# Other column cuts for the five matmuls of a weight tile in a decoder step: 362/362/364 and 272/272 in place of 352/352/384 and 288/256

## The chip, the core and the metric

The kernel runs on one NeuronCore of a Trainium2 chip. A core has a tensor engine (TensorE, in the profile PE, its weight loads PEld), a vector engine (VectorE, DVE), a scalar engine (ScalarE, ACT), GpSimd (POOL) and a queueing engine (SyncE, SP), which run side by side and wait for each other by semaphores. Matmul results go to PSUM, eight banks of 512 fp32 columns; everything else on the chip lies in SBUF. The metric is the device time of one execution in microseconds.

## The reference

One inference step of a two-layer decoder trunk. The tokens are a prompt of 512 positions and 8 samples of 4 positions, 544 in all, with a model width of 1024. Each layer is

```python
def swiglu(x, w_gate, w_up, w_down):
    return (jax.nn.silu(x @ w_gate) * (x @ w_up)) @ w_down

x = x + 0.5 * swiglu(rms_norm(x, ffn1_norm[l]), *f1)
x = x + mixer(rms_norm(x, mix_norm[l]))
x = x + 0.5 * swiglu(rms_norm(x, ffn2_norm[l]), *f2)
```

with `w_gate` and `w_up` of 1024 x 2816 and `w_down` of 2816 x 1024. The mixer of layer 0 is sliding-window attention beside a spatial gate, that of layer 1 a short convolution beside latent attention over a paged cache. At the end stands one more RMSNorm. All is fp32. Four SwiGLU blocks are computed in all, and they are what the change touches.

## The kernel before

**Layout.** Features lie on the 128 partitions, tokens along the free dimension: `x` is 128 x 8 x 544 (DT = 8 feature tiles, T = 544 tokens). A weight matrix comes in *panels*, the columns for 128 output features: 8 tiles of 128 x 128 for gate and up, 11 tiles (FT) for the half of `w_down` that goes with one half (CHUNKS = 2) of the hidden features.

**Numbers in two parts.** Matmuls take float32r operands. For precision each operand is split into a high part, rounded to float32r, and a low part, the rest: `w_hi` and `w_lo` of a panel (ScalarE writes the first at L1246, VectorE the second at L1580), and `hx` and `hid`, whose rows hold 544 high columns and behind them 544 low ones (2T = 1088). A product is hi x hi + hi x lo + lo x hi: the high weights meet all 1088 columns, the low weights only the first 544.

**`wide_panel`** (L645 to L665) does this for the SwiGLU panels, with five matmuls for each tile t: three with high weights over the columns 0:352, 352:704 and 704:1088 (PIECE = 352), two with low weights over 0:288 and 288:544 (LOW_CUT = 288). They go to three regions of PSUM, the tuple `one, two, three` for each of two slots:

```python
pieces = [(ps[:, 2 * s, BANK - PIECE:BANK], ps[:, 2 * s + 1, 0:PIECE], ps[:, 6 + s, 0:2 * T - 2 * PIECE]) for s in range(2)]
upper = [ps_flat[:, (2 * s + 1) * BANK - PIECE:(2 * s + 1) * BANK - PIECE + T] for s in range(2)]
lower = [(ps[:, 2 * s + 1, T - PIECE:PIECE], ps[:, 6 + s, 0:2 * T - 2 * PIECE]) for s in range(2)]
LOWER = 2 * PIECE - T
```

`one` ends at a bank's end and `two` begins the next, so that the results of the first 544 columns (`upper`) are contiguous. Those of the other 544 (`lower`) lie in two places: LOWER = 160 columns behind them, and 384 in the bank of `three`. The first low matmul adds tokens 0:288 to the first 288 columns of `one`. The second adds tokens 288:544 to `three`, from its column T + LOW_CUT - 2 * PIECE = 128 on, where the same tokens' hi x lo products are. `upper` and `lower` are added when they are read.

**Readers.** For gate and up, ScalarE copies `lower` to SBUF in two instructions (`copy_low`, L1269 and L1270) and VectorE adds `upper` (`gathered`, L1618). For the down projection VectorE adds all three parts to `x` (`wide_add_to_x`, L1632, L1634, L1635).

**`panel`** (L667 to L685) is another form of the same product, for the mixers' matrices: six matmuls of TH = 272 columns for each tile (high weights four times, low weights twice, all at L681), which go by turns to two banks.

**Order.** TensorE walks through the panels in one fixed order: SwiGLU, mixer, SwiGLU, SwiGLU, mixer, SwiGLU. Panels alternate between two slots of `raw`, `w_hi`, `w_lo` and PSUM. A panel's matmuls wait for its `w_lo` and for the readers of the panel two before; they aren't held up inside a panel but where the input tiles come one by one. The change leaves this order, the semaphores and the loads as they are.

Of the kernel before, what the change touches and what calls it, by code (L numbers as in the profile page):

```python
# [19 lines left out]
T = SEQ + NS  # L20
TH = T // 2
BANK = 512
PIECE = 352
LOW_CUT = 288
DT = D // P
D_FF = 2816
CHUNKS = 2
# [72 lines left out]
def decoder_step(nc, d):  # L100
    ctx = ExitStack()
    with ctx:
# [191 lines left out]
        acc = [ps[:, 2 * s:2 * s + 2, :] for s in range(2)]  # L294
# [5 lines that stand above are left out]
# [344 lines left out]
        def _(pe):  # L644
            def wide_panel(n, slot, rhs, tiles, wait_input=None, begin=True, end=True, first=False):  # L645

                if begin:
                    if not first:
                        pe.wait_ge(w_lo_done, n + 1)
                    if not (isinstance(n, int) and n < 2):  # L650
                        pe.wait_ge(acc_read, n - 1)
                one, two, three = pieces[slot]
                for t in tiles:
                    if wait_input is not None:
                        wait_input(t)
                    hi, lo = w_hi[slot][:, t * P:(t + 1) * P], w_lo[slot][:, t * P:(t + 1) * P]
                    opens = begin and t == tiles[0]
                    closes = end and t == tiles[-1]
                    pe.matmul(one, hi, rhs[:, t, 0:PIECE], start=opens, stop=False)  # L659
                    pe.matmul(two, hi, rhs[:, t, PIECE:2 * PIECE], start=opens, stop=closes)  # L660
                    pe.matmul(three, hi, rhs[:, t, 2 * PIECE:2 * T], start=opens, stop=False)  # L661
                    pe.matmul(one[:, 0:LOW_CUT], lo, rhs[:, t, 0:LOW_CUT], start=False, stop=closes)  # L662
                    last = pe.matmul(three[:, T + LOW_CUT - 2 * PIECE:2 * T - 2 * PIECE], lo, rhs[:, t, LOW_CUT:T], start=False, stop=closes)  # L663
                if end:
                    last.then_inc(panel_done, 1)  # L665

# [40 lines left out]
            def ffn(start, f, norm):  # L707
                for c in range(CHUNKS):
# [3 lines left out]
                    if c == 0:  # L712
                        def split_input(t):
                            if f == 0 and t == 0:
                                pe.wait_ge(first_lo, 1)
                            if f == 0 and t == DT // 2:
                                pe.wait_ge(w_lo_done, 1)
                            pe.wait_ge(hx_done, DT * norm + t + 1)
                        wide_panel(n0, n0 % 2, hx, range(DT), split_input, first=(f == 0))
                        if f:  # L720
                            stats(sumsq_steps(norm))
                        wide_panel(n0 + 1, (n0 + 1) % 2, hx, range(DT))
                        if f == 0:
                            wide_panel(2, 0, hx, range(DT // 2), end=False)
                            pe.wait_ge(consts_landed, CONSTS)
                            stats(0)
                            wide_panel(2, 0, hx, range(DT // 2, DT), begin=False)
                            wide_panel(3, 1, hx, range(DT))
                        i0 = 1 if f else 2
# [1679 lines left out]
```

## Time and profile before

| | |
|---|---|
| three runs | 2138.32, 2140.49, 2140.97 us (median 2140.49) |
| the profiled execution | 2138.32 us, its span 2136.6 us |
| TensorE matmuls | busy 2085.3 us (98%), 14550 of them |
| TensorE weight loads | busy 2004.9 us (94%), 14550 |
| VectorE / ScalarE / GpSimd | 1168.0 / 800.5 / 285.4 us |
| mean granted clock of TensorE | 0.990 |

The span runs from the first to the last instruction of the trace. The profile gives an instruction's start and duration. TensorE's matmuls overlap: the next one starts long before the one before it has written its last column, so a group's busy time or mean duration is more than the time it takes up, and the distance from start to start is what a matmul costs in a sequence. Every fp32r matmul has a weight load of its own of 128 columns, also where the weights are those of the matmul before. Line numbers are those of the kernel before.

### The profile page before, as it was taken

The page shows a single profiled execution, that of the slowest core. Times are in us where ns is not written, and L with a number is a line of the kernel's source. Part 1 is how long each engine was busy: PE and PEld are TensorE (multiplying, and loading weights), DVE is VectorE, ACT ScalarE, POOL GpSimd, SP SyncE. Part 2 cuts the span into 40 slices and gives each one's busy share as a digit, 9 for nine tenths or more (in the row PEclk, how much of TensorE's full clock was granted, in tenths as well). Part 3 has the DMA queues.
Part 4 walks back from the last instruction along what each step waited for, and adds up shares of the span by engine and source line. Part 5 has one row for each costly group of instructions (what it writes and reads, how often), then busy time and mean ns, then how long its engine had stood idle before and what let it go on. Part 6 is the DMA issues. An engine that isn't in the chain of part 4 may idle for free.

```text
span 2136.6 us, 38050 instructions
## 1 busy us (share of the span) xinstructions
PE 2085.3 (98%) x14550; PEld 2004.9 (94%) x14550; DVE 1168.0 (55%) x1604; ACT 800.5 (37%) x1260; POOL 285.4 (13%) x290
## 2 busy tenths in 40 slices
PE   8999999999999999999999999999989899999997
PEld 8999999997999999999999999999834799999997
DVE  6553555557665435555553555556835365535544
ACT  5331333327356313334651333222334246513331
POOL 0000111300320000022000001503145320000012
PEclk9999999999999999999999999999999999999999
DMA  3222443212132322222232223322489422322231
GB/s 135 84 99 84 120 122 101 96 64 79 60 102 90 108 76 88 92 95 79 89 103 78 85 88 101 115 91 85 138 233 277 133 87 91 103 76 88 88 101 69
DMA packets 68708, 218.60 MB, mean 102 GB/s; under 512 B 10186, under 2 KB 22645, under 8 KB 68544
## 3 DMA queue, kind: packets, MB, share of 16 engines
q1 hardware_dynamic: 58864, 191.00, 27.4%
q0 software_dynamic: 9184, 24.80, 4.1%
q10 hardware_dynamic: 576, 1.67, 0.2%
q8 instruction: 54, 0.88, 0.2%
q14 instruction: 30, 0.25, 0.0%
HBM read 212.67 MB, written 5.78 MB: 102 GB/s over the span
## 4 chain that ended last, share of the span: by engine, by line
PE 91%; DVE 4%; ACT 2%; SPq 1%; DMA 1%; issue 1%; DVEq 0%; ACTq 0%
PE ps L661 17%; PE ps L660 16%; PE ps L659 15%; PE ps L681 15%; PE ps L662 13%; PE ps L663 11%; DVE rinv L1590 1%; PE ps L1103 1%; SPq L536 1%; DVE w_lo L1580 1%; PE ps L1035 1%; PE ps L1130 1%; DMA keys<-pool_kt 0%; DMA x<-xT 0%; ACT prob L1358 0%
## 5 line engine op out<-in xcount | busy, mean ns | idle before, releaser
L1246 ACT ACTIVATE w_hi<-raw 128x1024 fp32r<-128x1024 f32 (+2 forms) x298 | 335.2, 1125 | 580.4 <-PE ps L663 382.0
L661 PE MATMUL ps<-hx,w_hi 128*128 128x384 f32 x1408 | 469.3, 333 | 0.0
L659 PE MATMUL ps<-hx,w_hi 128*128 128x352 f32 x1408 | 451.2, 320 | 8.9 <-DVE w_lo L1580 4.0
L660 PE MATMUL ps<-hx,w_hi 128*128 128x352 f32 x1408 | 454.3, 323 | 0.0
L662 PE MATMUL ps<-hx,w_lo 128*128 128x288 f32 x1408 | 412.4, 293 | 0.0
L1580 DVE TENSOR_TENSOR w_lo<-raw,w_hi 128x1024 fp32r<-128x1024 f32 (+2 forms) x298 | 401.9, 1349 | 16.9 <-ACT w_hi L1246 16.6
L663 PE MATMUL ps<-hx,w_lo 128*128 128x256 f32 x1408 | 395.4, 281 | 0.0
L659 PEld LDWEIGHTS ps<-hx,w_hi 128*128 128x128 f32 x1408 | 265.5, 189 | 10.6 <-issue 5.9
L663 PEld LDWEIGHTS ps<-hx,w_lo 128*128 128x128 f32 x1408 | 265.1, 188 | 0.0
L661 PEld LDWEIGHTS ps<-hx,w_hi 128*128 128x128 f32 x1408 | 264.8, 188 | 0.0
L660 PEld LDWEIGHTS ps<-hx,w_hi 128*128 128x128 f32 x1408 | 264.7, 188 | 0.2
L662 PEld LDWEIGHTS ps<-hx,w_lo 128*128 128x128 f32 x1408 | 264.0, 188 | 0.0
L661 PE MATMUL ps<-hid,w_hi 128*128 128x384 f32 x704 | 233.7, 332 | 0.0
L660 PE MATMUL ps<-hid,w_hi 128*128 128x352 f32 x704 | 226.7, 322 | 0.0
L659 PE MATMUL ps<-hid,w_hi 128*128 128x352 f32 x704 | 224.0, 318 | 0.0
L662 PE MATMUL ps<-hid,w_lo 128*128 128x288 f32 x704 | 205.6, 292 | 0.0
L1632 DVE SCALAR_TENSOR_TENSOR x<-ps,x 128x544 f32 (+1 forms) x64 | 46.4, 724 | 281.0 <-PE ps L663 281.0
L663 PE MATMUL ps<-hid,w_lo 128*128 128x256 f32 x704 | 197.1, 280 | 0.0
L681 PE MATMUL ps<-hx,w_hi 128*128 128x272 f32 x1120 | 189.4, 291 | 1.3 <-DVE w_lo L1580 1.3
L1618 DVE TENSOR_TENSOR gate<-ps,gate_low 128x544 f32<-128x544 f32 x87 | 63.0, 725 | 220.1 <-ACT gate_low L1270 219.4
L1618 DVE TENSOR_TENSOR up<-ps,up_low 128x544 f32<-128x544 f32 x87 | 63.0, 725 | 210.8 <-ACT up_low L1270 210.7
L681 PEld LDWEIGHTS ps<-hx,w_hi 128*128 128x128 f32 x1120 | 159.7, 189 | 4.4 <-issue 2.6
(332 smaller groups left out, 2990.2 us busy)
## 6 DMA issues: line engine op xcount, KB each, us to landing
raw<-gu SPq DMA_DIRECT2D x175, 512.0 KB, 3.7
raw<-down SPq DMA_DIRECT2D x64, 704.0 KB, 4.0
keys<-pool_kt SPq DMA_DIRECT2D x128, 144.0 KB, 4.2
vals<-pool_v POOLq DMA_DIRECT2D x128, 128.0 KB, 4.2
raw<-odd_in SPq DMA_DIRECT2D x21, 512.0 KB, 3.6
raw<-even_in SPq DMA_DIRECT2D x14, 512.0 KB, 3.6
raw<-even_out SPq DMA_DIRECT2D x8, 512.0 KB, 3.7
raw<-odd_out SPq DMA_DIRECT2D x8, 512.0 KB, 3.8
```

Of the source, the lines that this page charges most:

```text
L536: eng.dma_start(keys[u % K_SLOTS][:, i], d["pool_kt"][bass.ds(page, 1)].rearrange("a p j c -> (a p) j c"))\
L659: pe.matmul(one, hi, rhs[:, t, 0:PIECE], start=opens, stop=False)
L660: pe.matmul(two, hi, rhs[:, t, PIECE:2 * PIECE], start=opens, stop=closes)
L661: pe.matmul(three, hi, rhs[:, t, 2 * PIECE:2 * T], start=opens, stop=False)
L662: pe.matmul(one[:, 0:LOW_CUT], lo, rhs[:, t, 0:LOW_CUT], start=False, stop=closes)
L663: last = pe.matmul(three[:, T + LOW_CUT - 2 * PIECE:2 * T - 2 * PIECE], lo, rhs[:, t, LOW_CUT:T], start=False, stop=closes)
L681: last = pe.matmul(acc[slot][0:m, a, 0:TH], w, rhs[:, t, at0 + a * TH:at0 + (a + 1) * TH], start=(begin and t == tiles[0] and one == 0), s ...
L1035: last = pe.matmul(ps[r:r + VD, 4, j * P:SEQ], v_mla[:, j, h * VD:(h + 1) * VD], p_mla_t[:, s:s + BLOCKS - j, :], start=(j == 0), stop=(j ...
L1246: act.activation(w_hi[slot][:, 0:cols], raw[slot][:, 0:cols], ACT.Copy).then_inc(w_hi_done, 1)
L1580: dve.tensor_tensor(w_lo[slot][:, 0:cols], raw[slot][:, 0:cols], w_hi[slot][:, 0:cols].bitcast(F32), ALU.subtract).then_inc(w_lo_done, 1)
L1618: dve.tensor_tensor(out[:], upper[slot], low[:], ALU.add).then_inc(acc_read, 1)
L1632: dve.scalar_tensor_tensor(out=xm, in0=upper[slot], scalar=factor, in1=xm, op0=ALU.mult, op1=ALU.add).then_inc(x_upper, 1)
```

## The change

PIECE becomes 362 and the constant LOW_CUT goes; the low product is cut at TH = 272, in the middle. The three high matmuls read the columns 0:362, 362:724 and 724:1088, that is 362, 362 and 364, and the two low ones 0:272 and 272:544. In PSUM `one` begins at column 150 of its bank instead of 160, and the second low matmul at column 92 of `three` instead of 128. LOWER becomes 180, and the lower parts are 180 and 364 columns instead of 160 and 384. The number of matmuls, of weight loads and of columns stays.

```diff
@@ -20,8 +20,7 @@
 T = SEQ + NS
 TH = T // 2
 BANK = 512
-PIECE = 352
-LOW_CUT = 288
+PIECE = 362
 DT = D // P
 D_FF = 2816
 CHUNKS = 2
@@ -659,8 +658,8 @@
                     pe.matmul(one, hi, rhs[:, t, 0:PIECE], start=opens, stop=False)
                     pe.matmul(two, hi, rhs[:, t, PIECE:2 * PIECE], start=opens, stop=closes)
                     pe.matmul(three, hi, rhs[:, t, 2 * PIECE:2 * T], start=opens, stop=False)
-                    pe.matmul(one[:, 0:LOW_CUT], lo, rhs[:, t, 0:LOW_CUT], start=False, stop=closes)
-                    last = pe.matmul(three[:, T + LOW_CUT - 2 * PIECE:2 * T - 2 * PIECE], lo, rhs[:, t, LOW_CUT:T], start=False, stop=closes)
+                    pe.matmul(one[:, 0:TH], lo, rhs[:, t, 0:TH], start=False, stop=closes)
+                    last = pe.matmul(three[:, T + TH - 2 * PIECE:2 * T - 2 * PIECE], lo, rhs[:, t, TH:T], start=False, stop=closes)
                 if end:
                     last.then_inc(panel_done, 1)
```

## Rows read from the trace of the kernel before

**Rows 1.** The page, part 1: busy us (share of the span) xinstructions.

```profile
PE 2085.3 (98%) x14550; PEld 2004.9 (94%) x14550; DVE 1168.0 (55%) x1604; ACT 800.5 (37%) x1260; POOL 285.4 (13%) x290
```

**Rows 2.** Busy time by stretch, 340 to 400 us; PEclk is the granted clock.

```profile
340.00:400.00 60.00, 60.00 (x411) 60.00 (x410) 33.20 (x36) 16.06 (x17) 22.49 (x11) 1.00 0.27 90
```

**Rows 3.** The page, part 4: the chain that ended last, shares by line.

```profile
PE ps L661 17%; PE ps L660 16%; PE ps L659 15%; PE ps L681 15%; PE ps L662 13%; PE ps L663 11%; DVE rinv L1590 1%; PE ps L1103 1%; SPq L536 1%; DVE w_lo L1580 1%; PE ps L1035 1%; PE ps L1130 1%; DMA keys<-pool_kt 0%; DMA x<-xT 0%; ACT prob L1358 0%
```

**Rows 4.** The page, part 5: groups; busy us, mean ns of one.

```profile
L661 PE MATMUL ps<-hx,w_hi 128*128 128x384 f32 x1408 | 469.3, 333 | 0.0
...
L659 PE MATMUL ps<-hx,w_hi 128*128 128x352 f32 x1408 | 451.2, 320 | 8.9 <-DVE w_lo L1580 4.0
...
L662 PE MATMUL ps<-hx,w_lo 128*128 128x288 f32 x1408 | 412.4, 293 | 0.0
...
L663 PE MATMUL ps<-hx,w_lo 128*128 128x256 f32 x1408 | 395.4, 281 | 0.0
...
L659 PE MATMUL ps<-hid,w_hi 128*128 128x352 f32 x704 | 224.0, 318 | 0.0
...
L681 PE MATMUL ps<-hx,w_hi 128*128 128x272 f32 x1120 | 189.4, 291 | 1.3 <-DVE w_lo L1580 1.3
```

**Rows 5.** Instructions of L659, 340 to 440 us: duration min/median/max, first and last start.

```profile
L659 PE MATMUL ps<-hid,w_hi x88: 318/318/318, 343.4 to 407.2; 128*128 128x352 f32 x88
```

**Rows 6.** Instructions of L681, 1390 to 1480 us, the same columns.

```profile
L681 PE MATMUL ps<-hx,w_hi x480: 286/287/290, 1389.7 to 1480.0; 128*128 128x272 f32 x160
...
L681 PE MATMUL ps<-hx,w_lo x240: 287/288/289, 1390.1 to 1479.9; 128*128 128x272 f32 x120
```

**Rows 7.** Timeline of TensorE's matmuls: start us, us, instruction.

```profile
390.09 0.29 PE L662 MATMUL ps<-hid,w_lo 128*128 128x288 f32 x1
390.22 0.28 PE L663 MATMUL ps<-hid,w_lo 128*128 128x256 f32 x1
390.34 0.32 PE L659 MATMUL ps<-hid,w_hi 128*128 128x352 f32 x1
390.50 0.32 PE L660 MATMUL ps<-hid,w_hi 128*128 128x352 f32 x1
390.66 0.33 PE L661 MATMUL ps<-hid,w_hi 128*128 128x384 f32 x1
390.83 0.29 PE L662 MATMUL ps<-hid,w_lo 128*128 128x288 f32 x1
390.95 0.28 PE L663 MATMUL ps<-hid,w_lo 128*128 128x256 f32 x1
391.07 0.32 PE L659 MATMUL ps<-hid,w_hi 128*128 128x352 f32 x1
```

**Rows 8.** Timeline of TensorE's matmuls at L681, merged; x is the count.

```profile
1440.57 0.41 PE L681 MATMUL ps<-hx,w_lo 128*128 128x272 f32 x2
1440.82 0.66 PE L681 MATMUL ps<-hx,w_hi 128*128 128x272 f32 x4
1441.32 0.41 PE L681 MATMUL ps<-hx,w_lo 128*128 128x272 f32 x2
```

**Rows 9.** Instructions of L1269, L1270, L1634 and L1635, the whole span.

```profile
L1269 ACT ACTIVATE gate_low<-ps x88: 285/303/305, 18.7 to 2050.1; 128x160 f32<-128x160 f32 x88
...
L1270 ACT ACTIVATE gate_low<-ps x88: 482/486/487, 18.9 to 2050.3; 128x384 f32<-128x384 f32 x88
...
L1634 DVE SCALAR_TENSOR_TENSOR x<-ps,x x64: 323/324/326, 159.0 to 2121.3; 128x160 f32 x48, 128x160 f32<-128x160 f32 x16
...
L1635 DVE SCALAR_TENSOR_TENSOR x<-ps,x x64: 545/547/548, 159.2 to 2121.5; 128x384 f32 x48, 128x384 f32<-128x384 f32 x16
```

**Rows 10.** Who waited for whom, TensorE: us in total, times, longest us.

```profile
PE ps L659 <- DVE w_lo L1580: 4.0, 3, 1.3
```

**Rows 11.** Timeline of TensorE's weight loads.

```profile
390.22 0.19 PEld L659 LDWEIGHTS ps<-hid,w_hi 128*128 128x128 f32 x1
390.34 0.19 PEld L660 LDWEIGHTS ps<-hid,w_hi 128*128 128x128 f32 x1
```

## The prediction

> **What bounds the kernel now.** I read the page's totals first. TensorE is busy for 2085.3 of 2136.6 us, and the window from 340 to 400 us shows it busy without a break at a granted clock of 1.00, the 2.4 GHz level [rows 1, 2]. Then the chain that ended last: its shares by line give L659 to L663, the five matmuls of `wide_panel`, 17+16+15+13+11 = 72% of the span, and the matmul of `panel`, L681, 15% [rows 3]. So time that the five matmuls gain or lose is time of the kernel. Busy time is no measure of their cost, because matmuls overlap: one of L659 lasts 320 ns [rows 4], and the next starts 160 ns after it [rows 7]. What counts is the distance between starts.
>
> The groups by line and shape give the counts: 1408 rounds of the five matmuls read `hx` and 704 read `hid`, together 2112 [rows 4]. I call one such round (one t of `wide_panel`) a tile. The instructions of L659 in one window give a tile's length: 88 starts from 343.4 to 407.2 us, so 63.8 / 87 = 733.3 ns [rows 5]. All tiles are about 2112 x 0.7333 = 1549 us.
>
> **What a tile consists of.** Its five matmuls stream 352+352+384+288+256 = 1632 columns. At 2.4 GHz that is 680 ns. The tile takes 53.3 ns more, 10.7 ns for each of the five matmuls. I call this the excess of a matmul.
>
> The kernel contains a second form of the same product. `panel` streams the same 1632 columns as six matmuls of 272. Between 1389.7 and 1480.0 us there are 480+240 = 720 of them without a pause, so 90.3 / 719 = 125.6 ns each [rows 6]. 272 columns are 113.3 ns, so the excess is 12.3 ns, 1.6 ns more than a wide matmul has.
>
> This comparison is the heart of the matter. Suppose that a matmul costs a fixed time plus a time per column. Six matmuls take 753.6 ns and five take 733.3 ns for equal columns, so the fixed part would be 20.3 ns, and the columns would take 733.3 - 101.5 = 631.8 ns, or 0.387 ns each. The 2.4 GHz clock allows no less than 0.417 ns. So the straight line is ruled out: either the shape of a piece, or its place in the order, enters the excess. Only the first makes this edit matter.
>
> **The change, part by part.**
>
> 1. *Three high pieces, 352/352/384 to 362/362/364.* Nothing is added: three matmuls, three weight loads, 1088 columns as before. The order, the weights and the banks are as before. What is new is that the widths and the starts (0, 362, 724) are no longer multiples of 32 columns. In the kernel before, every width and start of the five is such a multiple (start 0, 352, 704; low 0, 288; in the bank 160, 0, 0, 160, 128). No row shows a matmul of 362 or 364, so its excess is bounded: from below by the 10.7 ns that the multiples of 32 have on average [rows 5], from above by the largest distance between starts that a single high piece shows, 0.16 us for 352 columns [rows 7], that is 13.3 ns. I take 12.3 ns, the value of the only shape in the trace that isn't a multiple of 32 [rows 6], since the new pieces have in common with it just what sets it apart.
> 2. *Two low pieces, 288/256 to 272/272.* Again 544 columns in two matmuls. This shape is in the trace, with the same kind of weights: 272 columns cost 125.6 ns, two of them 251 ns [rows 6]; the merged timeline of L681 shows the two low ones taking 0.25 us each time from their start to that of the next high one [rows 8]. The wide pair takes 390.34 - 390.09 = 0.25 and 391.07 - 390.83 = 0.24 us [rows 7], about 0.245. At 10 ns per digit this only says that the new pair isn't cheaper, and may be some ns dearer. I take 12.3 ns for each.
> 3. *The readers of the lower parts.* The first lower part grows from 160 to 180 columns and the second shrinks from 384 to 364. ScalarE's two copies take 303 and 486 ns, 0.82 ns per column; VectorE's two adds 324 and 547 ns, 1.0 ns per column [rows 9]. What one gains the other loses, in the same engine and back to back: nothing. Even an error of 20 ns here lies beside a panel of 8 x 0.733 = 5.9 us of matmuls; the five matmuls' largest wait for VectorE comes to 4.0 us in the whole kernel [rows 10]. No semaphore, queue, transfer or wait is moved or added.
>
> The sum: 5 x 12.26 = 61.3 ns of excess against 53.3, so a tile of 741.3 ns, 8.0 ns more. Times 2112 tiles that is 16.8 us. The profiled execution took 2138.32 us (its span of 2136.6 and 1.7 around it), so 2155.1; it was the lowest of the three runs, 2.2 us under their median of 2140.49. I say 2155.5.
>
> A rule speaks on the new starts. The Trainium skill, in "SBUF — State Buffer", Specifications, says that SBUF is read in lines of 16 bytes and that crossing to a new line costs. 352, 704, 288 and 272 columns are whole lines; 362 columns are 1448 bytes, 90.5 lines, so the first two high pieces share one line. By that rule alone, an estimate: one line of four columns more per tile, 1.7 ns, some 3.5 us in all. No row here starts a matmul inside a line.
>
> **The rivals.**
>
> *Only the low pair pays (slower, by less).* The excess could belong to the shorter matmuls, and the high pieces, about as long as before, keep 10.7. Then 3 x 10.67 + 2 x 12.26 = 56.5 ns, 3.2 ns more, 6.7 us, 2145. For it: every 12.3 in the trace is on a short matmul. Against it: L663 with 256 columns is shorter still, and is part of the 10.7 mean.
>
> *No change.* `panel` goes back and forth between two banks, `wide_panel` between three; if the 1.6 ns come from that order and not from widths, nothing changes, since order, banks and weights stay: 2138 to 2140.5. For it: columns and counts are untouched, and the two forms differ in their banks as well as in their widths, so that their rows can't part the two. Against it: nothing in the rows shows a bank as a cause. The Trainium skill, in "TensorE: Matmul & The Clock Gate", Back-to-back issue gap, would give this too: N/2.4 + 2.5 ns for each matmul. An estimate by it is 692.5 ns for a tile before and after. The measured 733.3 is 41 ns above, so the trace doesn't bear out its constant.
>
> *A floor under the short matmuls (faster).* If no matmul can follow another in less than about 125.6 ns, because its weights must be loaded, then L681's 272 columns sit on that floor, and in the wide tile only the 256 do. Solving: 4e + (352+352+384+288)/2.4 + 125.6 = 733.3 gives e = 8.6 ns for all above the floor. After: 1088/2.4 + 3 x 8.6 + 2 x 125.6 = 730.3 ns, 3.0 less, 6.4 us, 2132 to 2134. It decides only if the 256 columns really take those 125.6 ns, 18.9 over their streaming. For it: it fits both lengths, and the 256 are the shortest piece. Against it: the weight loads start 0.12 us apart in each tile, as at 390.22 and 390.34 [rows 11], and L659 starts 0.12 us after L663, at 390.34 and again at 391.07 [rows 7], below such a floor.
>
> *Dearer than assumed.* High pieces of 13.3 ns and a partly filled piece at each odd start give up to 3 x 2.7 + 2 x 1.6 = 11.3 ns more, 24 us: 2162; a further step per odd start would lead to 2170 or beyond.
>
> **How the numbers follow.** All five pay 12.3 or about that, 0.38 (2150 to 2160); dearer, 0.10; the low pair only, 0.15; no change, 0.22; the floor, 0.15. About 0.2% (4.3 us) is what a measurement of this kernel can tell from no change. Slower by more: 0.38 + 0.10 + 0.15 = 0.63, less a little for a low pair that ends inside the bound, so 0.62. Same: 0.23. Faster: 0.15. The range goes down to 2135, which takes in no change and leaves out the full floor case, and up to 2171, which takes in the dearer bound; about 2 in 10 stay out.
>
> **What would show it.** In the profile after, the matmul of the first piece in the same window: 88 starts should span 87 x 0.741 = 64.5 us and not 63.8 (low pair only: 64.1; floor: 63.5). L681's 125.6 ns must stay. Step 2 is right if the low pair takes 251 ns on average, from its first start to that of the next tile, step 1 if the three high pieces take the remaining 490 (they are some 488 now). ScalarE's copies should be 319 and 470 ns. What would make me wrong: a tile that stays at 733, which would put the 1.6 ns down to order; or a high piece that costs several ns more for its start inside a line, which no row before can show.

## The result, and the profile after

The changed kernel takes 2191.98 us (median of four runs, 2191.57 to 2193.57), the kernel before 2140.73 us (four runs, the three shown above among them, 2138.32 to 2147.93). The ratio is 1.0235, with a 95% interval from 1.021 to 1.026. It is slower by 51 us; 15 had been forecast as the likeliest, and 2171 us as the upper end of the range. The profiled execution took 2195.16 us, 3 us over the median, and its span is 2193.2 us.

The page of the changed kernel, whose lines are one lower from L658 on (L658 to L662 are the five matmuls, L680 is `panel`'s):

```profile
span 2193.2 us, 38050 instructions
...
PE 2138.5 (98%) x14550; PEld 2058.0 (94%) x14550; DVE 1168.1 (53%) x1604; ACT 800.4 (36%) x1260; POOL 285.6 (13%) x290
...
PE ps L659 16%; PE ps L660 16%; PE ps L658 16%; PE ps L680 14%; PE ps L661 12%; PE ps L662 12%; SPq L535 1%; DVE rinv L1589 1%; PE ps L1102 1%; DMA keys<-pool_kt 1%; DVE w_lo L1579 1%; SPq L516 0%; DMA x<-xT 0%; PE ps L1129 0%; ACT prob L1357 0%
...
L658 PE MATMUL ps<-hx,w_hi 128*128 128x362 f32 x1408 | 463.5, 329 | 8.6 <-DVE w_lo L1579 3.8
L659 PE MATMUL ps<-hx,w_hi 128*128 128x362 f32 x1408 | 469.1, 333 | 0.0
L660 PE MATMUL ps<-hx,w_hi 128*128 128x364 f32 x1408 | 464.2, 330 | 0.0
L661 PE MATMUL ps<-hx,w_lo 128*128 128x272 f32 x1408 | 413.0, 293 | 0.0
```

VectorE and ScalarE do the same work in the same time as before [rows 1], the chain has the same main members [rows 3], and the wait for `w_lo` is 3.8 us against 4.0 [rows 10]. No wait was added on the five matmuls; TensorE's busy time grew by 53 us. Nor is it the clock: in the window from 340 to 400 us the granted clock is 1.00, as before [rows 2].

```profile
340.00:400.00 60.00, 60.00 (x397) 60.00 (x396) 33.35 (x37) 18.21 (x22) 17.86 (x9) 1.00 0.30 98
```

The matmuls themselves are further apart. The instructions of the first piece, in the last panels of the first block and in the gate and up panels of the sixth half:

```profile
L658 PE MATMUL ps<-hid,w_hi x87: 327/328/328, 352.7 to 418.0; 128*128 128x362 f32 x87
...
L658 PE MATMUL ps<-hx,w_hi x176: 327/328/328, 1212.9 to 1345.9; 128*128 128x362 f32 x176
```

The second row gives (1345.9 - 1212.9) / 175 = 760.0 ns per tile, the first 759.3 within the tenth of a microsecond of its ends. Before it was 733.3 [rows 5]. The timeline of one tile after:

```profile
390.67 0.33 PE L658 MATMUL ps<-hid,w_hi 128*128 128x362 f32 x1
390.84 0.33 PE L659 MATMUL ps<-hid,w_hi 128*128 128x362 f32 x1
391.01 0.33 PE L660 MATMUL ps<-hid,w_hi 128*128 128x364 f32 x1
391.18 0.29 PE L661 MATMUL ps<-hid,w_lo 128*128 128x272 f32 x1
391.31 0.29 PE L662 MATMUL ps<-hid,w_lo 128*128 128x272 f32 x1
391.43 0.33 PE L658 MATMUL ps<-hid,w_hi 128*128 128x362 f32 x1
```

The three high pieces take 0.51 us from start to start where they took 0.49 [rows 7], the low pair 0.25. The trace holds the starts in whole nanoseconds. By them the high pieces take 503.4 ns after and, in a 733.3 tile, 485.8 before, where 490 had been forecast, and the low pair 256.6 after and 247.5 before, where 251 had been forecast. The high pieces hold two thirds of the 26.7 ns, the low pair one third.

Two things stayed as forecast. `panel` with its 272 columns, which the change doesn't touch, and ScalarE's copies of the lower parts:

```profile
L680 PE MATMUL ps<-hx,w_hi x479: 286/287/291, 1430.8 to 1520.9; 128*128 128x272 f32 x160
...
L680 PE MATMUL ps<-hx,w_lo x240: 287/288/289, 1430.9 to 1520.6; 128*128 128x272 f32 x120
```

```profile
L1268 ACT ACTIVATE gate_low<-ps x88: 302/320/322, 18.8 to 2104.2; 128x180 f32<-128x180 f32 x88
...
L1269 ACT ACTIVATE gate_low<-ps x88: 466/472/472, 19.0 to 2104.4; 128x364 f32<-128x364 f32 x88
```

90.1 us / 718 = 125.5 ns [rows 6], and 320 and 472 ns where 319 and 470 were worked out.

**The kernel before has two tile lengths.** I had read its tile from one window, 343 to 407 us [rows 5]. The same view in three other stretches of the same trace:

```profile
L659 PE MATMUL ps<-hx,w_hi x94: 323/323/323, 77.8 to 147.3; 128*128 128x352 f32 x94
...
L659 PE MATMUL ps<-hid,w_hi x87: 318/318/319, 150.5 to 213.6; 128*128 128x352 f32 x87
...
L659 PE MATMUL ps<-hx,w_hi x176: 318/318/318, 1178.4 to 1306.8; 128*128 128x352 f32 x176
```

The first is 69.5 / 93 = 747 ns, the other two are 733.7 ns. By the nanoseconds of the starts, 180 undisturbed tiles take 746.7 ns and 1900 take 733.3; in the changed kernel 2061 of 2104 lie within 1 ns of 760.0. The instruction's own duration tells the two apart, 323 and 318 ns. So the sum of the difference is 1900 x 26.7 + 180 x 13.3 = 53.1 us. TensorE's wait for the cached keys (L1103, L1102 after) grew from 5.7 to 9.0 us. Together that is 56.4 of the 56.6 us between the spans; what is left is small terms of either sign, such as the mixers' wait for `w_lo`, 4.1 us after and 3.1 before. Who waited for whom, before and after:

```profile
PE ps L1103 <- DMA keys<-pool_kt: 5.7, 4, 2.5
```

```profile
PE ps L1102 <- DMA keys<-pool_kt: 9.0, 6, 2.9
```

### The profile page after: what moved, and what is told of

It reads as the page before. It is cut to its first block, busy times and chain, and to the rows that moved or that the text cites. A ratio compares the mean times of both kernels' runs of the same rounds, so it can differ in the third digit from the quotient of the medians.

```text
span 2193.2 us, 38050 instructions
## 1 busy us (share of the span) xinstructions
PE 2138.5 (98%) x14550; PEld 2058.0 (94%) x14550; DVE 1168.1 (53%) x1604; ACT 800.4 (36%) x1260; POOL 285.6 (13%) x290
## 4 chain that ended last, share of the span: by engine, by line
PE 91%; DVE 4%; SPq 2%; ACT 1%; DMA 1%; issue 1%; DVEq 0%; ACTq 0%
PE ps L659 16%; PE ps L660 16%; PE ps L658 16%; PE ps L680 14%; PE ps L661 12%; PE ps L662 12%; SPq L535 1%; DVE rinv L1589 1%; PE ps L1102 1%; DMA keys<-pool_kt 1%; DVE w_lo L1579 1%; SPq L516 0%; DMA x<-xT 0%; PE ps L1129 0%; ACT prob L1357 0%
## 5 line engine op out<-in xcount | busy, mean ns | idle before, releaser
L658 PE MATMUL ps<-hx,w_hi 128*128 128x362 f32 x1408 | 463.5, 329 | 8.6 <-DVE w_lo L1579 3.8
L659 PE MATMUL ps<-hx,w_hi 128*128 128x362 f32 x1408 | 469.1, 333 | 0.0
L660 PE MATMUL ps<-hx,w_hi 128*128 128x364 f32 x1408 | 464.2, 330 | 0.0
L661 PE MATMUL ps<-hx,w_lo 128*128 128x272 f32 x1408 | 413.0, 293 | 0.0
L662 PE MATMUL ps<-hx,w_lo 128*128 128x272 f32 x1408 | 407.5, 289 | 0.0
L658 PEld LDWEIGHTS ps<-hx,w_hi 128*128 128x128 f32 x1408 | 265.0, 188 | 10.3 <-issue 5.7
L660 PEld LDWEIGHTS ps<-hx,w_hi 128*128 128x128 f32 x1408 | 269.7, 192 | 0.0
L659 PEld LDWEIGHTS ps<-hx,w_hi 128*128 128x128 f32 x1408 | 269.6, 191 | 0.2
L662 PEld LDWEIGHTS ps<-hx,w_lo 128*128 128x128 f32 x1408 | 269.5, 191 | 0.0
L659 PE MATMUL ps<-hid,w_hi 128*128 128x362 f32 x704 | 234.0, 332 | 0.0
L660 PE MATMUL ps<-hid,w_hi 128*128 128x364 f32 x704 | 231.6, 329 | 0.0
L658 PE MATMUL ps<-hid,w_hi 128*128 128x362 f32 x704 | 230.7, 328 | 0.0
L661 PE MATMUL ps<-hid,w_lo 128*128 128x272 f32 x704 | 206.3, 293 | 0.0
L662 PE MATMUL ps<-hid,w_lo 128*128 128x272 f32 x704 | 203.5, 289 | 0.0
L680 PE MATMUL ps<-hx,w_hi 128*128 128x272 f32 x1120 | 190.1, 292 | 1.3 <-DVE w_lo L1579 1.3
L680 PEld LDWEIGHTS ps<-hx,w_hi 128*128 128x128 f32 x1120 | 160.4, 190 | 4.5 <-issue 2.6
```

Source lines behind the costliest of these rows:

```text
L661: pe.matmul(one[:, 0:TH], lo, rhs[:, t, 0:TH], start=False, stop=closes)
L662: last = pe.matmul(three[:, T + TH - 2 * PIECE:2 * T - 2 * PIECE], lo, rhs[:, t, TH:T], start=False, stop=closes)
L680: last = pe.matmul(acc[slot][0:m, a, 0:TH], w, rhs[:, t, at0 + a * TH:at0 + (a + 1) * TH], start=(begin and t == tiles[0] and one == 0), s ...
```

## The experiments

The questions: which of the two cuts costs, and whether it is widths, starts in SBUF or starts in PSUM. Each comparison with the kernel before is against runs on the same chip at the same time. There its runs lay between 2144 and 2161 us, with medians of 2150.8 and 2147.3. The maps with another case in each half, and the two runs of SBUF places, are one execution each.

A tile length worked out from a profile row is good to about 0.6 ns, as the row prints its ends to 0.1 us. The lengths in the tables are from the nanoseconds of the starts, in stretches that nothing interrupts.

### One part of the change at a time

`low272` keeps the high pieces and halves the low product, `high362` does the reverse, and `cut368` takes multiples of 16 columns:

```diff
 PIECE = 352
-LOW_CUT = 288
+LOW_CUT = 272
```

```diff
-PIECE = 352
+PIECE = 362
 LOW_CUT = 288
```

```diff
-PIECE = 352
+PIECE = 368
 LOW_CUT = 288
```

> High pieces as before (352/352/384), low pair 272/272 (starts 0 and 272 in hx, column 112 of its bank). What the changed kernel shows is 26.7 ns more per tile. Theory A (widths: a matmul is charged for its columns rounded up): if rounding is to 16 columns nothing changes, 733 ns; if to 32, the two 272 cost 288 each and the tile takes 733 + 13 = 746 ns, 28 us more in all. Theory B (a start off a 64-byte line, in SBUF or in PSUM, costs): 272 columns are 17 such lines and 112 are 7, so no change, 733 ns. Theory C (my prediction's step, 12.3 ns of excess for each 272): 736.5 ns, 7 us more.

> High pieces 362/362/364 as in the changed kernel, low pair 288/256 as before. Theory A with rounding to 16: 368+368+368 for 1088 columns, 16 columns more, 740 ns; to 32: 384 x 3, 64 more, 760 ns. Theory B: the starts 362 and 724 in hx and 150 and 108 in PSUM are all off a line, so nearly all of the 26.7 ns, 755 to 760 ns and 45 to 55 us more. Theory C: 5 ns more, 738 ns.

> High pieces 368/368/352, low pair 288/256: all widths and starts are multiples of 16 columns (64 bytes) but not of 32. Theory A with 16 or B with 64-byte lines: 733 ns, the time of before. If the step is 32 columns (128 bytes): 384+384+352 or the misaligned starts 368, 736 (and 144, 96 in PSUM) cost, 745 to 760 ns, 25 to 55 us more. Theory C (not a multiple of 32 pays 12.3): 736.5 ns.

| | median us | ratio to before | interval | tile, ns |
|---|---|---|---|---|
| `low272` | 2165.68 | 1.0070 | 1.0042 to 1.0097 | 742.2, then 753.3 |
| `high362` | 2180.21 | 1.0137 | 1.0105 to 1.0169 | 753.3 |
| `cut368` | 2164.56 | 1.0056 | 1.0028 to 1.0083 | 746.7 |

The first piece's instructions in `low272`, in the second and the sixth half of the same execution:

```profile
L659 PE MATMUL ps<-hx,w_hi x176: 322/322/324, 211.1 to 341.0; 128*128 128x352 f32 x176
...
L659 PE MATMUL ps<-hx,w_hi x176: 322/322/323, 1191.3 to 1323.1; 128*128 128x352 f32 x176
```

and in `high362` and in `cut368`, the sixth half:

```profile
L659 PE MATMUL ps<-hx,w_hi x176: 327/327/328, 1202.2 to 1334.0; 128*128 128x362 f32 x176
```

```profile
L659 PE MATMUL ps<-hx,w_hi x176: 326/326/326, 1194.9 to 1325.5; 128*128 128x368 f32 x176
```

129.9 / 175 = 742.3 and 131.8 / 175 = 753.1 ns: one and the same code has two tile lengths, and keeps the first for the four halves of the first two SwiGLU blocks and the second for those of the last two. Each part of the change costs, but the parts don't add up: taken from 733.3, the low one is worth 8.9 or 20.0 ns, the high one 20.0, both together 26.7. (The ratios to the kernel before are lower than these lengths ask for, because the runs of the kernel before taken beside these three were some 10 us slower than the profiled one that gave 733.3.) Theory C (a price per matmul) and theory A are both out as they stand: no price that belongs to a matmul's width gives two values for one set of widths. `cut368` has all starts and widths on 64 bytes and still never reached 733.3, so neither a rounding to 16 columns nor lines of 64 bytes explains it.

### Eight cuts in one execution

To read many cases from one run, a table gives each half of a SwiGLU block its own cuts. `pieces`, `upper`, `lower` and LOWER become functions of the half:

```diff
+GEO = ((352, 288, 0, 0), (354, 288, 0, 0), ...)   # PIECE, low cut, column of the third region, columns more for `two`
-                    pe.matmul(two, hi, rhs[:, t, PIECE:2 * PIECE], start=opens, stop=closes)
+                    pe.matmul(two, hi, rhs[:, t, piece:2 * piece + extra], start=opens, stop=closes)
...
+                    section[0] = CHUNKS * f + c
```

`map_piece` changes PIECE, `psum_start` the column at which the third region begins in its bank, `width_two` the width of the second high matmul alone.

> The eight SwiGLU halves each take another PIECE, 352, 354, 356, 360, 364, 368, 376, 384 in this order, low cut 288 in all; the tile's length is read from the starts in each half. Theory A (width, rounded up to 16 columns): by the three widths 733, 740 (354+354+380 to 368+368+384: 32 columns, 13 ns), the same for all up to 368, which falls back to 733. Theory B (lines): a cost that depends on how even the start is: 354 worst, then 356, 360 less, 368 and 384 none. A 16-byte line alone (4 columns) would make only 354 dear and leave 356, 360, 364 at 733.

> All cuts as before. Only the region of the third piece moves in its bank, another start in each of the eight SwiGLU halves: column 0, 2, 4, 8, 12, 16, 32, 64. Theory P (an uneven start in PSUM costs): 733 ns at 0, 16, 32, 64, several ns more at 2 to 12. Theory S or W (starts in SBUF, widths): no effect of the column. Theory L (a tile settles into one of a few cycle lengths, each a multiple of 6.67 ns, and which one is chosen by how the stream was last interrupted): 733.3 or 746.7 ns in each half, in no order that follows the column.

> All cuts and starts as before. Only the second high matmul gets wider: it reads and writes 0, 2, 4, 8, 12, 16, 32, 64 columns beyond its piece (they go to columns of its bank that nobody reads, so the outputs stay). Straight line at 2.4 GHz: 0.42 ns per column, 733.3 to 760.0 ns. Theory W (rounded up to 16 columns): 6.67 ns more from 2 to 16, 13.3 at 32, 26.7 at 64. Theory L: lengths that are multiples of 6.67 ns, never less than the straight line, so several widths share one length.

A caution for these maps: each is one execution with its cases in one order, and one and the same code can show two lengths. A difference of 13 ns between two halves can therefore be the case or the pattern. PIECE = 368 with 288/256 gave 746.7 both here and in all of `cut368`; 352/288 gave 733.3 in the gate and up panels and 746.7 in the down panels of `map_piece`, and the reverse in `psum_start`.

The tile in each half, gate and up / down panels, worked out from the starts of the first piece:

| half | `map_piece` | ns | `psum_start` | ns | `width_two` | ns |
|---|---|---|---|---|---|---|
| 1 | 352 | 733.3 / 746.7 | 0 | 746.7 / 733.3 | +0 | 746.7 / 733.3 |
| 2 | 354 | 746.7 | 2 | 733.3 | +2 | 750.0 |
| 3 | 356 | 746.7 | 4 | 733.3 | +4 | 746.7 |
| 4 | 360 | 760.0 | 8 | 733.3 | +8 | 746.7 |
| 5 | 364 | 740.0 | 12 | 746.7 | +12 | 760.0 |
| 6 | 368 | 746.7 | 16 | 746.7 | +16 | 753.3 |
| 7 | 376 | 743.3 | 32 | 746.7 | +32 | 760.0 |
| 8 | 384 | 740.0 | 64 | 746.7 | +64 | 773.3 |

The rows behind it for `psum_start`, the halves with column 2, 8 and 16:

```profile
L671 PE MATMUL ps<-hx,w_hi x176: 318/318/318, 211.2 to 339.5; 128*128 128x352 f32 x176
...
L671 PE MATMUL ps<-hx,w_hi x176: 318/318/318, 785.4 to 913.8; 128*128 128x352 f32 x176
...
L671 PE MATMUL ps<-hx,w_hi x176: 323/323/323, 1178.6 to 1309.2; 128*128 128x352 f32 x176
```

They give 733.1, 733.7 and 746.3 ns. Column 0 has both lengths; 2, 4 and 8, uneven ones, have the short one and 12, 16, 32 and 64 the long one, which isn't what theory P asks. These are the two lengths of the kernel before. The switch comes at the start of the third block, where TensorE pauses for its input, and not at a change of column within a block. Column 32 even has a few tiles of 733 at the start of the fourth block. So the start of the third region and of the second low matmul in it shows no effect. The start of `one`, 150 instead of 160 in the changed kernel, was not moved by itself in any run.

The rows for `width_two`, with 2, 8, 16 and 64 columns more:

```profile
L671 PE MATMUL ps<-hx,w_hi x176: 318/322/325, 212.8 to 344.1; 128*128 128x352 f32 x176
...
L671 PE MATMUL ps<-hx,w_hi x176: 318/319/319, 797.4 to 928.1; 128*128 128x352 f32 x176
...
L671 PE MATMUL ps<-hx,w_hi x176: 323/323/323, 1197.5 to 1329.4; 128*128 128x352 f32 x176
...
L671 PE MATMUL ps<-hx,w_hi x176: 319/323/325, 1966.1 to 2101.5; 128*128 128x352 f32 x176
```

Counted from 746.7, 16, 32 and 64 columns more cost exactly their 6.7, 13.3 and 26.7 ns. Only with 16 do the other four distances stay those of the 746.7 tile, though (second piece 169.2 ns for 162.5). Eight columns more cost nothing over 746.7, two cost 3.3 ns and twelve 13.3. That is no rounding up either, since +2 is dearer than +8 and +12 dearer than +16. In `map_piece` 364 is cheaper than 360 by 20 ns. What repeats is the set of lengths: 733.3, 740.0, 746.7, 753.3 and 760.0 are 110 to 114 times 6.667 ns, and 743.3 and 750.0 are that over two tiles.

### Where the reads lie in SBUF

`sbuf_row` makes the rows of `hx` 2 columns longer. That moves tile t of `hx` by 8t bytes and everything behind `hx`, with `hid` and the weights, by 64 bytes. `weight_start` moves the weights of slot 1 by 64 bytes against those of slot 0. It also changes their order in SBUF from `w_hi` 0 and 1, `w_lo` 0 and 1 to `w_hi` 0, `w_lo` 0, `w_hi` 1, `w_lo` 1, so that two of the four lie another 5632 bytes off. Widths, PSUM and instructions stay.

```diff
-        hx = place("hx", [P, DT, 2 * T], F32R)
+        hx = place("hx", [P, DT, 2 * T + 2], F32R)
```

```diff
+            w_hi.append(place(f"w_hi{s}", [P, FT * P], F32R))
+            w_lo.append(place(f"w_lo{s}", [P, FT * P], F32R))
+            top[0] += 64
```

> All cuts as before. The rows of hx are 2 columns longer, so that with tile t every read of hx starts 8*t bytes off its place of before, and widths and PSUM are as before. hid keeps its rows. Theory S (a read that starts off a 16- or 64-byte line costs): the tiles of hx with t > 0 are longer than 733 ns and t = 0 not, while hid stays at 733.3; all eight of one panel then differ. Theory W or P: 733.3 (or 746.7) for both.

> All cuts as before. The weights of slot 1 lie 64 bytes further than before against those of slot 0 and against hx and hid. Theory S2 (the weight load and the stream of the matmul read SBUF together, and where the two lie to each other decides how often one holds up the other): tiles of every other panel have another length than 733.3 ns. Theory W, P: no change. Theory L: 733.3 or 746.7 in long stretches, not by panel.

The fourth half of `sbuf_row`, `hx` and `hid`, and the second half of `weight_start`:

```profile
L659 PE MATMUL ps<-hx,w_hi x176: 319/324/329, 796.2 to 928.5; 128*128 128x352 f32 x176
...
L659 PE MATMUL ps<-hid,w_hi x88: 318/318/325, 929.2 to 993.1; 128*128 128x352 f32 x88
```

```profile
L662 PE MATMUL ps<-hx,w_hi x176: 318/323/327, 213.3 to 343.8; 128*128 128x352 f32 x176
```

With shifted rows the `hx` tiles settle at 755.8 ns on average in all eight halves, while those of `hid`, which moved by 64 bytes together with the weights, settle at 733.3 (in the first half at 746.7). The eight tiles of a panel take 754, 756, 752, 765, 763, 753, 745 and 759 ns, nearly the same in panel after panel. The length follows the tile, though not by how even its shift is. The tile with t = 0 is long too. Its row isn't shifted, but its weights lie 64 bytes further from it than before: against the weights, tile t is off by 64 - 8t bytes.

With only the weights moved, the two slots part, as expected. Two panels of the fourth half, one after the other, the first with the weights of slot 1, the second with those of slot 0:

```profile
L662 PE MATMUL ps<-hx,w_hi x8: 318/322/323, 810.8 to 816.0; 128*128 128x352 f32 x8
```

```profile
L662 PE MATMUL ps<-hx,w_hi x8: 318/318/330, 816.7 to 821.9; 128*128 128x352 f32 x8
```

In each panel of slot 1 the tiles go up and down between 738 and 754 ns. In each panel of slot 0 they take 757, 760 and 747 ns and then the 733.3 of before, although its `w_lo` lies 5632 bytes elsewhere. This goes on by turns through the half; other halves have 746.7 in place of 733.3. The mean is 742.9 or 745.4 ns in the gate and up panels. So what matters is how the stream and the weights lie to each other. Both runs took longer (2170.88 and 2160.53 us beside 2149.26 for the kernel before, one run each).

If that is so, a shift of the weights must also change the changed kernel. `weights_before` and `weights_after` shift the weights of the gate and up panels by another amount in each half, under the old and the new cuts:

```diff
+W_AT = (0, 16, 32, 48, 2, 4, 8, 24)
-                    hi, lo = w_hi[slot][:, t * P:(t + 1) * P], w_lo[slot][:, t * P:(t + 1) * P]
+                    hi, lo = w_hi[slot][:, at0 + t * P:at0 + (t + 1) * P], w_lo[slot][:, at0 + t * P:at0 + (t + 1) * P]
```

> Cuts as before (352/352/384, 288/256). In the gate and up panels of each SwiGLU half both slots' weights (high and low) lie 0, 16, 32, 48, 2, 4, 8, 24 columns of 4 bytes further, in this order; in the down panels they lie as before. Theory S2 (where the weight load reads against where the matmul's stream reads decides): the gate and up tiles have a length of their own in each half, multiples of 6.67 ns over one to three tiles for shifts of whole 64 bytes, and 16 columns repeats what slot 1 showed in the run before (746.7 and 733.3 by turns become one of the two); the down tiles stay at 733.3 or 746.7. Theory L without places: 733.3 or 746.7 in all halves whatever the shift.

> The changed kernel's cuts (362/362/364, 272/272), weights of the gate and up panels shifted as in the run before it. If the starts 362 and 724 are dear because of where they lie against the weights, some shift brings the tile down from 760.0 towards 740, and shifts differ from each other; the down tiles stay at 760.0. If the odd widths are dear by themselves, 760.0 for every shift.

| columns further | 0 | 16 | 32 | 48 | 2 | 4 | 8 | 24 |
|---|---|---|---|---|---|---|---|---|
| old cuts, gate and up, ns | 746.7 | 743.3 | 750.0 | 742.2 | 740.0 | 746.7 | 753.3 | 746.7 |
| new cuts, gate and up, ns | 760.0 | 745.0 | 751.1 | 753.3 | 753.3 | 753.3 | 753.3 | 753.3 |

Down panels, not shifted: 733.3 under the old cuts but for the sixth half at 746.7, 760.0 under the new ones in all halves. Two rows of `weights_after`, the second half, shifted and not shifted:

```profile
L673 PE MATMUL ps<-hx,w_hi x176: 324/326/330, 217.3 to 347.7; 128*128 128x362 f32 x176
...
L673 PE MATMUL ps<-hid,w_hi x87: 326/328/328, 348.4 to 413.8; 128*128 128x362 f32 x87
```

Every shift helps the new cuts, by 7 to 15 ns, and for the old cuts every shift is dearer than the 733.3 that they reach without one (in this run in the down panels; the one unshifted half of gate and up has 746.7). The 16 columns under the old cuts give tiles of 738 and 748 ns by turns, the alternation that slot 1 showed in `weight_start`. A shift of 8 columns makes the old cuts as slow as the new ones with it. What the cuts are worth depends on where they fall against the weights.

### Are multiples of 32 cheap as such?

> All widths and starts are multiples of 32 columns, but other ones in each half: PIECE and low cut 352/288, 352/256, 352/320, 320/288, 384/256, 320/256, 416/288, 384/320. The straight line gives all the same length. My prediction's step (multiples of 32 are the cheap ones): all at 733.3. Theory L with S2: lengths between 733.3 and 760 also among these, since the run with PIECE = 384 and 288 had 740.0; perhaps one under 733.3, which would be a faster kernel.

| PIECE / low cut | 352/288 | 352/256 | 352/320 | 320/288 | 384/256 | 320/256 | 416/288 | 384/320 |
|---|---|---|---|---|---|---|---|---|
| ns | 746.7, 733.3 | 740.0 | 751.1 | 740.0 | 746.7 | 748.9 | 750.0 | 746.7 |

The second half (352/256) and the fifth (384/256):

```profile
L671 PE MATMUL ps<-hx,w_hi x176: 318/322/322, 212.8 to 342.3; 128*128 128x352 f32 x176
...
L671 PE MATMUL ps<-hx,w_hi x151: 340/340/340, 1013.9 to 1125.9; 128*128 128x384 f32 x151
```

They aren't. Only 352/288 reaches 733.3; swapping its low pair (256 first, then 288) costs 6.7 ns. No cut in any run went under 733.3, so none of them is a faster kernel than the one before.

### The changed kernel with its weights 64 bytes further

```diff
+        top[0] += 64
         w_hi = [place(f"w_hi{s}", [P, FT * P], F32R) for s in range(2)]
```

> The changed kernel, with all weights (and what follows them) 64 bytes further in SBUF; widths, starts in hx, hid and PSUM, and the instructions are those of the changed kernel. Theory S2 (the place of the weights against the stream sets the tile's length): the gate and up tiles take 745.1 ns, as in the half with 16 columns of the run before, and so do the down tiles; 14.9 ns less for 2112 tiles, 31 us less than the changed kernel's 2192, about 2160, and the ratio to the kernel before near 1.01 instead of 1.0235. Theory W (the odd widths or the odd starts as such are dear): 2192 again. The mixers' matmul of 272 columns may leave its 125.6 ns too, either way.

```profile
L659 PE MATMUL ps<-hx,w_hi x176: 324/326/330, 1191.1 to 1321.5; 128*128 128x362 f32 x176
...
L659 PE MATMUL ps<-hid,w_hi x88: 324/326/330, 1125.5 to 1190.3; 128*128 128x362 f32 x88
```

130.4 / 175 = 745.1 and 64.8 / 87 = 744.8 ns, in all halves (745.0 by the nanoseconds), as forecast from one half of the run before. The mixers' matmul keeps its 125.5 ns. The low pair now takes 250.5 ns, close to the 251 that the prediction gave it. Median 2167.08 us (eight runs, 2157.83 to 2171.17), ratio to the kernel before 1.0075 (1.0048 to 1.0102) where the changed kernel had 1.0235. The spans of the two profiled executions are 2165.2 and 2193.2 us. With the same cuts, the same widths and the same instructions, 64 bytes gave back 28 us by the spans, against the 31 that 2112 tiles times 14.9 ns come to; for the other 3 us I have no account. The kernel stays slower than the one before.

## Why the prediction was wrong, point by point

- *TensorE is the bound, and the five matmuls are on the path for the whole length of the SwiGLU blocks.* Right. 53.1 of the 56.6 us between the spans are tile lengths.
- *Readers, waits and transfers neither gain nor lose.* Right: the copies take 320 and 472 ns, and no wait of the five matmuls grew by more than 0.1 us. One wait in a mixer, for the cached keys, is 3.3 us longer.
- *L681 keeps its 125.6 ns.* Right, 125.5.
- *A tile is 680 ns of columns and five excesses, and the excess belongs to shape or order.* This is the step that failed, with the term of the sum that rests on it, "12.3 ns, the value of the only shape in the trace that isn't a multiple of 32". The five excesses come to 80 ns, 16.0 each, not to 61.3. A tile's length isn't a sum of prices. By the nanoseconds of the starts, the five of a 733.3 tile lie 9, 14, 9, 8 and 12 ns over their columns and those of a 760.0 tile 14, 21, 15, 17 and 13, so that two matmuls of one width differ within one tile. One set of widths in one order has two lengths in one execution (733.3 and 746.7 before, 742.2 and 753.3 in `low272`), the two parts of the change give 20 and 9 to 20 ns but 26.7 together, and moving the weights by 64 bytes under unchanged matmuls takes 15 of the 26.7 ns away. I had argued that what isn't a straight line must be shape or order. The place in SBUF was one more possibility, and so was what the stream had done before; the first changes the length by itself, and the second is how I read the two lengths of unchanged code.
- *The upper bound for a high piece, 13.3 ns from one distance between starts.* Too low, and no bound: in the changed kernel the three take 0.51 us for 453 ns of columns, and the second of them lies 21 ns over its own. The rows print starts to 10 ns, so 0.16 us could not fix 13.3 ns; by the nanoseconds the second piece had 14 already before. The lower bound of 10.7 ns was no bound either: it is the mean of five, and the first and third piece had 9.
- *The direction, and the rivals.* Slower was right. The rival with only the low pair and the one with dearer pieces both reckoned per piece, and the dearer one ended at 2162, or 2170 with one more step. The floor is out: the kernel with two 272 got slower, and the 256 columns before took 119 ns to the next start, not 125.6. The rival of no change may have been right that `panel`'s 1.6 ns don't come from widths, which no run settles, but it gave the time of no change.
- *The rules.* The straight line of the Trainium skill ("TensorE: Matmul & The Clock Gate", Back-to-back issue gap) holds here for its slope where the pattern stays, as with 16 columns more in `width_two`: 6.7 ns, 0.417 each. Its 2.5 ns don't hold: 10.7 to 16.0 were measured per matmul in a tile. That section has the line for a matmul taken by itself and says that in a stream the weight loads set the spacing too, and every matmul here has one. The 16-byte lines of the Trainium skill ("SBUF — State Buffer", Specifications) led to an estimate of 3.5 us. The rule pointed the right way, but all starts of `cut368` are on whole lines and its tile is 746.7 ns in every half.
- *What the rows before had shown already.* L659 has a mean of 320 ns on `hx` and 318 on `hid` [rows 4]; its durations are 323 in the first stretch and 318 in the others. Reading one more window would have shown that the tile has no single length, and so that a difference of 1.6 ns per matmul between two forms can't carry a sum.

What isn't settled: which mechanism ties the two reads together. That the stream of the matmul and the loading of the weights hold each other up in SBUF fits the shifts, but no row shows it. Nor is it settled where the other 11.7 of the 26.7 ns come from: under the new cuts no shift tried went below 745.0. `after_moved` also moved all tensors behind the weights, though `weights_after` did not and had the same 745.0. The runs of the kernel before spread from 2138 to 2161 us; if 180 of 2112 tiles at 746.7 ns give 2138.3, none would give 2136 and all 2164, which would account for it. `psum_start` fits: it has 1200 tiles at 746.7, which by this sum is 2152 us, and took 2149.66. But of the slowest runs of the kernel before there is no trace.

## What to carry to other kernels

Before pricing an edit per instruction, read the cycle of the loop in several stretches of the trace: where one loop shows two lengths, it settles into patterns, and a sum of prices is worth little. Here a cut that balances the pieces cost 2.35% of a kernel bound by float32r matmuls, and 64 bytes of padding ahead of the weights gave back about half of it. Try a few cuts and paddings on the chip, each in its own part of one execution, and read them from the starts. Then confirm the chosen one in a kernel of its own, as one part of an execution can be in another pattern.

## What the runs showed of the hardware that I had not expected

- The settled tiles repeat in cycles of one to four tiles, and a cycle is a whole number of 6.67 ns, the time of 16 columns at 2.4 GHz: 733.3, 740.0, 746.7, 753.3, 760.0 and 773.3 ns with one tile, 743.3 and 750.0 with two, 742.2 (738, 742, 747), 748.9 and 751.1 with three, 745.0 (740, 743, 751, 746) with four. In `sbuf_row` the cycle is the eight tiles of a panel, 755.8 ns each on average.
- A pattern lasts for hundreds of tiles, also across panels and from `hx` to `hid`. In the kernel before, `low272` and `psum_start` the same widths changed their length for good (733.3 or 746.7; 742.2 or 753.3) only at or just behind a pause of TensorE.
- The place of the weights in SBUF changes the rate of unchanged matmuls: with 8 columns (32 bytes) further the tile takes 753.3 ns against 733.3 or 746.7 without, although TensorE waits for nothing and the granted clock is 1.00 there. 5632 bytes nearer for the `w_lo` of slot 0 in `weight_start` left its settled length at 733.3 or 746.7. The column of the third region in its PSUM bank showed no effect from 0 to 64.
